# An attention kernel's opening loads: the latent weights' scratch space moved, the queue's order redrawn

## The edit

The scratch space of the transposed w_uq moves out of `sc` and into the two key tiles `KA_ckv` and `KA_v`, whose columns of ones are therefore written later, after wcomb. The 24 pieces of w_in go round the eight homes in another order, and the first eight have one home each; the queue no longer waits for wcomb (`ps_wcomb`) ahead of homes 6 and 7. In the planner, w_out waits for the last piece of w_in and for the index keys (5, 1), the first load of the cached stream waits for w_out, and the first prompt row tile waits for the constants. The homes, which do not change, and then the diff, cut to its core:

```diff
@@ -123,8 +123,10 @@
     cst = sb("cst", [128, 2], F32)
 
     KT = sb("KT", [128, 16, 4, 128], BF16)
-    KA_ckv = sb("KA_ckv", [128, 16, 129], BF16)
-    KA_v = sb("KA_v", [128, 16, 2, 65], BF16)
+    KA_ckv_t = sb("KA_ckv", [128, 2064], BF16)
+    KA_v_t = sb("KA_v", [128, 2080], BF16)
+    KA_ckv = KA_ckv_t[:].rearrange("p (k d) -> p k d", k=16)
+    KA_v = KA_v_t[:].rearrange("p (k g d) -> p k g d", k=16, g=2)
     nkT = sb("nkT", [128, 4, 128], BF16)
     XB = [sb("xb%d" % j, [128, 1024], F32) for j in range(3)]
...
 
-    W_SLOT = [0, 1, 2, 3, 4, 5, 0, 1, 5, 0, 1, 6, 7, 5, 0, 1, 6, 7, 5, 0, 1, 5, 0, 1]
+    W_SLOT = [0, 1, 2, 3, 4, 5, 6, 7, 0, 1, 5, 6, 7, 0, 1, 5, 6, 7, 0, 1, 5, 0, 1, 5]
 
...
             if n == 1:
-                out.append(("PE", ("wcB", 3)))
+                out += [("PE", ("wcB", 3)), ("SP", ("consts",))]
             if n == 2:
                 out.append(("DVE", ("bias", 0)))
...
             if it == 0 and i == S:
-                out += [("DVE", ("cvw", 18)), ("POOL", ("cvw", 21))]
+                out += [("DVE", ("cvw", 20)), ("POOL", ("cvw", 23))]
             return out
...
@@ -577,11 +579,13 @@
             return [("PE", s_)] + ([("PE", ("D", S, s_[1] - 2, 7))] if s_[1] >= 2 else [])
         if k == "wout":
             m = s_[1]
-            return ([("POOL", ("wout", m - 2))] if m >= 2 else [("DVE", ("wuv",))] if m == 1 else []) if en == "SP" else [("SP", s_)]
+            if en == "POOL":
+                return [("SP", s_)]
+            return [("POOL", ("wout", m - 2))] if m >= 2 else [("SP", ("ldw", 23)), ("SP", ("kidx", 5, 1))] + ([("DVE", ("wuv",))] if m == 1 else [])
         if k == "bias":
             return [("POOL", ("wout", 6)), ("POOL", ("wout", 7))] if en == "SP" else [("SP", s_)]
         if k == "load":
-            return {1: [("DVE", ("bias", 1))], 2: [("POOL", ("kidx", 7, 3))]}.get(s_[1], [])
+            return {0: [("SP", ("wout", 7))], 1: [("DVE", ("bias", 1))], 2: [("POOL", ("kidx", 7, 3))]}.get(s_[1], [])
         if k == "wqs":
             return []
...
             return [("ACT", ("wcA", 4)), ("ACT", ("wcA", 5))] + ([("ACT", ("wcB", s_[1] - 2))] if s_[1] >= 2 else [])
         if k == "pad":
-            return [("POOL", s_)] if en == "DVE" else []
+            return [("POOL", s_), ("PE", ("wcB", 3))] if en == "DVE" else []
         if k == "ldw":
             m = w_before(s_[1])
-            return [("PE", ("wcB", 3))] if m is None else [(cv_engine(m), ("cvw", m))] if m >= 8 else []
+            return [(cv_engine(m), ("cvw", m))] if m >= 8 else []
         if k == "cvw":
             return [("SP", ("ldw", s_[1]))] + ([(cv_engine(s_[1]), ("cvw", s_[1] - 2))] if s_[1] >= 10 else [])
...
     target[("wqs",)] = 4.0
-    target[("pad",)] = 10.0
+    target[("pad",)] = 26.0
     spread(target, 5.0, 18.0, *one(*[("wcA", q) for q in range(6)] + [("wcB", q) for q in range(4)]))
...
     wq = [cf[0][:, 0:1024], cf[1][:, 0:1024]]
-    uqT = sc[0:64, 2048:4096].rearrange("p (h j) -> p h j", h=8)
+    uqT = [ka[0:64, 0:2048].bitcast(F32).rearrange("p (h j) -> p h j", h=4) for ka in (KA_ckv_t, KA_v_t)]
     ukT = XB[1][0:64, :].rearrange("p (h c) -> p h c", h=8)
...
             h, jc = 2 * q + j // 2, j % 2
-            last = e.matmul(bank(q % 2)[:, j * 128:(j + 1) * 128], lhsT=uqT[:, h, jc * 128:(jc + 1) * 128], rhs=ukT[:, h, :], start=True, stop=True)
+            last = e.matmul(bank(q % 2)[:, j * 128:(j + 1) * 128], lhsT=uqT[h // 4][:, h % 4, jc * 128:(jc + 1) * 128], rhs=ukT[:, h, :], start=True, stop=True)
         last.then_inc(sig("pe_set", "ps_wcomb", q), 1)
...
@@ -1208,8 +1212,6 @@
             last = it == NITER - 1
             e.memset(two[:, 0, it:it + 1], 2.0 ** -(it + 1))
             e.memset(two[:, 1, it:it + 1], -2.0 ** -(it + 1) if last else -2.0 ** -(it + 2))
-        e.memset(KA_ckv[:, :, 128:129], 1.0)
-        e.memset(KA_v[:, :, :, 64:65], 1.0)
         e.memset(gA[2][:, :, 128:129], 1.0)
         e.memset(gV[2][:, :, :, 64:65], 1.0)
         e.memset(mdiag[:], 0.0).then_inc(sig("dve_set", "mdiag0"), 1)
@@ -1232,6 +1234,9 @@
 
     def dve_pad(ve):
         ve.wait_ge(*at("ppad"))
+        ve.wait_ge(*at("ps_wcomb", 3))
+        ve.e.memset(KA_ckv[:, :, 128:129], 1.0)
+        ve.e.memset(KA_v[:, :, :, 64:65], 1.0)
         ve.e.memset(qpe_b[:, 256:352], 0.0).then_inc(sig("dve_set", "tpad"), 1)
 
...
@@ -1401,8 +1406,6 @@
             if i == S and c in (0, 2, 4, 6):
                 for k in {0: (3,), 2: (2,), 4: (11, 16), 6: (12, 17)}[c]:
                     ve.wait_ge(*at("cv", k))
-                if c >= 4:
-                    ve.wait_ge(*at("ps_wcomb", 3))
             if c == 0 and i != S:
                 if i <= 3:
...
         if i == S:
-            en.wait_ge(*at("cv", 18))
-            en.wait_ge(*at("cv", 21))
+            en.wait_ge(*at("cv", 20))
+            en.wait_ge(*at("cv", 23))
         elif i in (2, 3):
             en.wait_ge(*at("ps_s", unit_no[last_unit_of[(S, "s")]]))
...
         ac.wait_ge(*at("ps_wc_a", q))
-        dst = uqT[:, 2 * q:2 * q + 2, :] if q < 4 else ukT[:, 4 * (q - 4):4 * (q - 3), :]
+        dst = uqT[q // 2][:, 2 * (q % 2):2 * (q % 2) + 2, :] if q < 4 else ukT[:, 4 * (q - 4):4 * (q - 3), :]
         ac.e.activation(out=dst.rearrange("p a b -> p (a b)"), in_=bank(q % 2)[0:64, :], func=AF.Copy).then_inc(sig("act_set", "wc_a", q), 1)
...
             e.dma_start(out=o, in_=i).then_inc(sig("ld_smallw", "smallw", by=16), 16)
         e.dma_start(out=xb("x", S), in_=xs).then_inc(sig("ld_xb%d" % (x_no[("x", S)] % 3), "ld_x", S, by=16), 16)
-        for k in range(6):
+        for k in range(8):
             sp_ldw(sp, k)
         for n in range(4):
             sp_kif(sp, n)
-        for k in range(6, 8):
-            sp_ldw(sp, k)
         e.dma_start(out=wq[0][:, 0:768], in_=d_wuq[0:128, :]).then_inc(sig("ld_wq0", by=16), 16)
         e.dma_start(out=wq[0][:, 768:1024], in_=d_wuk[:, 0:256]).then_inc(sig("ld_wq0", "ld_wq", 0, by=16), 16)
...
@@ -1949,8 +1950,6 @@
         kc, c0 = k % 8, 0
         if w_before(k) is not None:
             sp.wait_ge(*at("cv", w_before(k)))
-        elif W_SLOT[k] >= 6:
-            sp.wait_ge(*at("ps_wcomb", 3))
         for (a, b) in [(1440, 2280)] if k < 8 else [(0, 928)] if k < 16 else [(928, 1440), (2280, 2792)]:
             sp.e.dma_start(out=WST[W_SLOT[k]][:, c0:c0 + b - a], in_=d_win[kc * 128:(kc + 1) * 128, a:b]).then_inc(
                 sig("ld_w%d" % W_SLOT[k], "ld_w", k, by=16), 16)
```

More of the change, by code:

```diff
@@ L346, in parts @@
             return {"SP": 0.2, "POOL": 0.7, "PE": 0.25, kic_engine(s_[2]): 0.5 if s_[2] % 2 == 0 else 0.36}
-        return {"wqs": {"DVE": 2.0}, "wcA": {"PE": 1.1, "ACT": 0.6}, "wcB": {"PE": 1.1, "ACT": 0.6}, "pad": {"POOL": 6.0, "DVE": 0.1},
+        return {"wqs": {"DVE": 2.0}, "wcA": {"PE": 1.1, "ACT": 0.6}, "wcB": {"PE": 1.1, "ACT": 0.6}, "pad": {"POOL": 6.0, "DVE": 0.3},
                 "ldw": {"SP": 0.1}, "wuv": {"DVE": 0.45}, "consts": {"SP": 0.3}, "bw": {"DVE": 0.6}, "mfin": {"DVE": 2.2}, "dfin": {"DVE": 2.2}, "x": {"SP": 0.1}, "y": {"SP": 0.1},
```

## What the kernel has to compute

```python
z = rmsnorm(x, norm_g) @ w_in        # 1024 -> 2792, split into 11 parts
cq = rmsnorm(c_q, q_norm_g); q = einsum('btc,che->bthe', cq, w_uq)
q_nope, q_pe = q[..., :64], rope(q[..., 64:], pos)
q_lat = einsum('bthn,chn->bthc', q_nope, w_uk)       # latent query
# group A: attention over all admissible keys, on the latents
s = (q_lat . ckv + q_pe . kpe) * 96 ** -0.5;  o_lat = softmax(s) @ ckv
# group B: an indexer scores every key, 256 are kept
score = sum_h relu(q_idx_h . k_idx * 64 ** -0.5) * w_idx_h
sel = top_k(score, 256)
o_b = softmax(q_b . k[sel] * 64 ** -0.5 + bias(pos[sel] - pos_q)) @ v[sel]
o_a = einsum('bthc,chv->bthv', o_lat, w_uv)
y = x + concat(o_a * silu(gate_a), o_b * silu(gate_b)) @ w_out; rmsnorm(y)
```

## Where the time went without the edit

| | before |
|---|---|
| median of 3 runs | 1303.47 us |
| lowest, highest | 1303.44, 1334.02 us |
| the profiled execution's own time | 1301.56 us |
| its span (slowest core; fastest) | 1300.0 us (1293.0 us) |
| mean granted clock of the cores | 0.900 to 0.904 |
| PE, DVE, ACT, POOL busy, share of span | 76%, 70%, 74%, 25% |

### Its profile

The page is one execution under the profiler, slowest core; times in us unless marked ns, Lnnn a source line. Parts: engine busy times, 40 slices in busy tenths (PEclk is TensorE's granted clock), DMA queues, the critical chain, the costliest instruction groups (busy, mean ns, idle before and its releaser), DMA issues.

```text
span 1300.0 us, 27715 instructions; the slowest of 8 cores (1293.0 to 1300.0 us)
## 1 busy us (share of the span) xinstructions
PE 992.8 (76%) x7908; PEld 534.3 (41%) x7908; DVE 910.8 (70%) x2196; ACT 963.1 (74%) x1704; POOL 326.9 (25%) x766
## 2 busy tenths in 40 slices
PE   2667600999989877896897888889888888777785
PEld 2423200777755434453444443434344434333332
DVE  5377877334346777877888888888888888786531
ACT  2455666655546576796996989898989998996873
POOL 4584020545311233222222222221221111110100
PEclk9756655999989888998998999999999999998998
DMA  8685000977411201101101010101010101000000
GB/s 250 199 258 144 9 0 5 269 206 193 127 62 46 79 10 57 47 15 54 58 2 57 2 58 14 44 23 36 1 57 4 55 2 57 2 17 2 17 1 17
DMA packets 62867, 83.09 MB, mean 64 GB/s; under 512 B 19328, under 2 KB 39552, under 8 KB 62720
## 3 DMA queue, kind: packets, MB, share of 16 engines
q1 hardware_dynamic: 62720, 81.33, 20.8%
HBM read 68.15 MB, written 13.09 MB: 62 GB/s over the span
## 4 chain that ended last, share of the span: by engine, by line
PE 52%; ACT 16%; issue 14%; DVE 10%; DMA 4%; POOL 2%; SPq 1%; DVEq 0%; ACTq 0%; POOLq 0%
PE psx L864 8%; ACT sb_mb L1760 6%; ACT sb_P L1768 5%; PE psx L957 4%; PE psx L1060 4%; PE psx L1062 4%; PE psx L1109 4%; PE psx L1116 3%; PE psx L1050 3%; PE psx L978 3%; PE psx L1051 3%; DVE sb_sc L1414 2%; PE psx L1087 2%; ACT sb_rr L1746 2%; DVE sb_mb L1478 1%
## 5 line engine op out<-in xcount | busy, mean ns | idle before, releaser
L1768 ACT ACTIVATE sb_P<-psx 128x512 bf16<-128x512 f32 x676 | 418.3, 625 | 116.6 <-PE psx L1036 56.6
L1478 DVE TENSOR_SCALAR_CACHE_REDUCE sb_mb<-sb_sc,sb_bis 128x1664 bf16<-128x1664 f32 (+13 forms) x159 | 243.5, 1532 | 77.6 <-POOL sb_bis L1896 75.3
L1746 ACT ACTIVATE sb_rr<-psx,sb_wabs 128x512 f32<-128x512 f32 (+4 forms) x376 | 252.5, 679 | 37.4 <-DVE sb_sc L1414 16.8
L1414 DVE SCALAR_TENSOR_TENSOR sb_sc<-sb_rr,sb_wsgn,sb_sc 128x512 f32<-128x512 f32 (+4 forms) x329 | 229.7, 698 | 28.9 <-ACT sb_rr L1746 14.7
L1760 ACT ACTIVATE sb_mb<-sb_sc,sb_bis 128x2464 bf16<-128x2464 f32 (+14 forms) x145 | 212.7, 1467 | 37.4 <-DVE sb_bis L1497 34.7
L864 PE MATMUL psx<-sb_w_in_b,sb_hT 128*128 128x512 bf16 (+2 forms) x800 | 187.4, 382 | 16.8 <-DVE sb_sga L1316 3.6
L1109 PE MATMUL psx<-sb_KA_ckv,sb_P 128*128 128x129 bf16 x1088 | 106.1, 222 | 43.7 <-ACT sb_P L1768 40.4
L978 PE MATMUL psx<-sb_KT,sb_qiT 128*128 128x512 bf16 (+3 forms) x304 | 109.7, 363 | 20.0 <-ACT sb_rr L1746 14.8
L1109 PEld LDWEIGHTS psx<-sb_KA_ckv,sb_P 128*128 128x128 bf16 x1088 | 74.3, 98 | 117.0 <-issue 96.1
L864 PEld LDWEIGHTS psx<-sb_w_in_b,sb_hT 128*128 128x128 bf16 x800 | 78.4, 103 | 102.2 <-issue 40.1
L1060 PE MATMUL psx<-sb_qbT,sb_KT 128*128 128x512 bf16 x272 | 108.4, 399 | 9.5 <-DVE sb_mb L1507 5.4
(11 more groups left out here) (236 smaller groups left out, 1862.0 us busy)
## 6 DMA issues: line engine op xcount, KB each, us to landing
sb_xb<-xp SPq DMA_DIRECT2D x32, 512.0 KB, 4.1
y_p<-sb_xb SPq DMA_DIRECT2D x16, 512.0 KB, 2.6
sb_cf<-c_ckv SPq DMA_DIRECT2D x24, 256.0 KB, 3.7
sb_cf<-c_k SPq DMA_DIRECT2D x24, 256.0 KB, 4.2
sb_cf<-c_v SPq DMA_DIRECT2D x24, 256.0 KB, 4.6
sb_cf<-c_kidx SPq DMA_DIRECT2D x18, 128.0 KB, 7.5
sb_cf<-w_out SPq DMA_DIRECT2D x4, 512.0 KB, 7.0
sb_xb<-w_out SPq DMA_DIRECT2D x4, 512.0 KB, 7.7
```

The lines of the kernel that those rows point to most:

```text
L1414: e.scalar_tensor_tensor(out=dst, in0=rr[no % NRR][:, 0:n], scalar=wsgn[:, h:h + 1], in1=dst, op0=ALU.mult, op1=ALU.add).then_inc(sig("dve ...
L1478: e.tensor_scalar(out=t["mb"][:, 0:nd], in0=t["sc"][:, 0:nd], scalar1=bis[:, 0:1], scalar2=None, op0=ALU.is_ge, op1=ALU.add, accum_out=bis ...
L1746: e.activation(out=rr[no % NRR][:, 0:n], in_=w_bank("dot", key)[:, 0:n], func=AF.Relu, scale=wabs[:, h:h + 1]).then_inc(sig("act_idx", "rr ...
L1768: e.activation(out=Pt[no % 3][0:f["nk"], :], in_=bank(no % 2)[0:f["nk"], :], func=AF.Exp).then_inc(sig("act_att", "P", no), 1)
```

## Expected

The prediction took VectorE's accumulation of the indexer's scores and its loads, in the first 155 us, as the bound: -9.5 - 3 + 1 = -11.5 us, so 1303.5 - 11.5 = 1292 us, range 1281 to 1304 us.

## Timing with the edit

Faster: a run takes 0.86% less time than it did.

| | before | after |
|---|---|---|
| median | 1303.46 us (20 runs) | 1290.45 us (20 runs) |
| lowest, highest | 1300.01, 1334.02 us | 1287.23, 1305.41 us |
| ratio after to before | | 0.9914, 95% interval 0.9894 to 0.9935 |
| the profiled execution's own time | 1301.56 us | 1305.41 us |
| spans of cores 0 to 5 | 1293.0 to 1300.0 us | 1277.7 to 1286.1 us |

By the medians the kernel is 13.0 us faster (1.0%); the ratio of 0.9914 stands for 11.2 us (0.9%). In the profiled execution of after, cores 6 and 7 ran the stretch from 1000 to 1200 us at a granted clock of 0.80, the other six at 0.97 to 0.99, and ended some 20 us later than most of these, so a single execution can hide the whole gain.

What follows compares the result with a forecast made beforehand.

Steps and rivals of the forecast that it cites:

- The waiter: Before the bisection: the queue issues a piece of w_in that waits for the combined weights' last matmul, stopping everything behind it.
- One step of the wait: Chunk 2's keys, issued at 43.20 us, land 7.17 us later; VectorE's next instruction, their copy, stands idle for 9.53 us.
- the part of the change credited: Latent weights in the keys' homes let new piece 11 and its neighbours move 9 to 10 us of transfers into the hole.
- the wait of VectorE at the keys: Before the bisection, at the copy of chunk 2's keys: the whole wait goes away, -9.5 us.
- waits for w_in: VectorE's smaller waits for w_in after the wait at the keys: -3 us.
- The term for the tables: VectorE's 3.96 us wait for a table, tables landing near 120 us, may grow a few microseconds; charged +1 us.
- w_out's chain: Two homes wide, behind the keys: four rounds are about 35 us, then a table of 5.19 us.
- The gain reaches the end: Everything after the bisection is one chain starting when it ends, so the full 11.5 us should reach the end.
- the way to the other side: Later tables stop VectorE in scores or bisection for the 9.5 us won and some 7 more, near 1310 us; no separate chance.

## Looking back

### Why the prediction was near in size and wrong about the cause

**The main cause.** One queue issues all loads in order, and before the change it stood still from 24.3 to 40.9 us (core 3) at the first load of the cached stream, which has to wait for the transposes of w_uq and w_uk, while index keys and w_in stood behind it. The change gains 13.0 us (ratio 0.9914) because it puts that load, and w_out with the same wait, behind them, and because what then follows still lands in time. With the change complete but that one load back in its old place in the queue, all other engines' orders untouched, the kernel took 1309.05 us and VectorE stood idle for 19.45 us in one piece.

**The waiter was misnamed.** The prediction said that the queue stopped at a piece of w_in, waiting for the last matmul of the combined weights. That wait exists, but it comes later: the piece goes out at 62.24 us, just after that matmul. The load that ended the stop was in the queue's own timeline (`sb_cf<-c_ckv` at 40.88 us); the diff was read for a removed wait, and the hole in the DMA share was put down to it without asking what the queue issued first behind the hole.

**One step of the wait was read too directly.** The prediction had VectorE idle for 9.53 us before a copy of the keys loaded at 43.20 us. The keys of that copy had come with the opening loads. The copy waited for the last product of the first chunk of scores, and TensorE issues this one behind the transposes of the new keys, for which it had waited 8.39 us. The length is the same; the path goes through GpSimd and TensorE. Behind that idle time TensorE's granted clock was 0.50, the lower of its two levels (1.2 GHz), from 50 to 60 us on all eight cores; in the changed kernel it was 0.61 to 1.00 there. A group of four products took 0.61 us at 0.50 and 0.40 us at the higher level. This may be a part of what the stop costs; no run separates it.

**So the part of the change credited was the wrong one.** The prediction said that the latent weights' new scratch space and the new homes let 9 to 10 us of transfers move into the hole. With the homes, their rotation and the scratch alone the kernel took 1309.46 us, 0.3% slower than before (interval 0.17% to 0.44%), because the queue stopped as before and VectorE had more conversions of w_in to wait for. With the homes of before, the stream's first load and w_out moved back, the first prompt rows left in their early place and the bias tables taken in after the last score, it took 1291.50 us (ratio 0.9881), as fast as the change within the intervals. What the homes do in the change is less well shown. The last piece of w_in is issued at 68 us; with the old homes and the planner's three new waits, at 82 us (core 3; means of the eight cores 70 and 79 us). What stands behind w_in then came late: ScalarE waited 9.1 us for the prompt rows (core 3) and the kernel took 1302.96 us; with the rows early, VectorE waited 7.2 us for a table and it took 1300.99 us. But in these runs a conversion that frees a home of w_in was also held for some 5 us beside GpSimd's memsets on five of the eight cores (last section), and no run parts the two causes.

**The terms of the sum.** The prediction took away 9.5 us for the wait of VectorE at the keys, 3 us for waits for w_in, and added 1 us for the tables: -11.5 us. The wait at the keys did go, but the third chunk of scores, which needed those keys, began only 5.1 us earlier (73.9 to 68.8 us, mean of 8 cores), as the first began 4.3 us later behind more conversions. Summed over 40 us to the bisection's first count, VectorE's idle time fell from 31.3 to 15.0 us: waits for TensorE by 5.9, for w_in by 4.2, for the tables by 3.1, for ScalarE by 2.9 us. Against this VectorE had some 4.3 us more work left at 40 us, which leaves the 12.0 us by which the bisection begins sooner. The term for the tables had the wrong sign: w_out's chain took 39.8 us from its first issue at 72.1 to the tables' at 111.9 (35 us had been reckoned), yet VectorE came to the table later in its order, and the wait shrank from 4.0 to 0.9 us. That -11.5 us lies so near is therefore in part luck: the sum had no term for the late start or for ScalarE, took too much for the keys, and gave the tables the wrong sign.

**What held.** The gain reaches the end: 12.0 us at the bisection's first count, 11.9 us at the first load behind the bisection, 13.0 us in the time. The stop of VectorE at a late table, named as the way to the other side, did not come in the change; it came, with 7.2 us, in the run with the old homes and early rows. The 1.5 us by which the sum was short lie inside the interval of the ratio (0.9894 to 0.9935, 8.5 to 13.8 us of gain).

### What to carry to other kernels

For a queue that issues in order, find for each hole in the transfers the first thing issued behind it and read that load's wait in the source; a wait that the diff happens to remove is only a candidate. Where a planner fixes the order, each run-time wait that it does not know of can put a load too early and stop all behind it: here the planner had no dependency of the stream's first load or of w_out on the transposes. Removing such a stop pays only if the loads that come behind it still land before the in-order engines reach their users: with the homes of before, 17 us of stop removed gave 2 us, and 14 us once the prompt rows and the tables were also out of the way. And look at what the moved work now runs beside: with the hole gone, conversions came to lie beside memsets that they had missed before, and took some microseconds longer.

### What the runs showed of the hardware

A conversion on VectorE was held while GpSimd wrote memsets. The same instruction on the same tiles took 0.85 us when it ended before them and 5.27 us when they ran beside it. TensorE then waited for what VectorE writes next (first block, last line). VectorE and GpSimd, first in the run with the three waits and the old homes, then in the one with the rows early (core 3):

```profile
33.80 5.27 DVE L1179 TENSOR_SCALAR sb_w_in_b<-sb_KT,sb_normg_t 128x928 bf16<-128x928 f32 x1 [2.59 <-DMA sb_KT<-w_in]
...
40.42 0.61 PE L990 MATMUL psx<-sb_KT,sb_qiT 64*32 64x512 bf16 x4 [8.23 <-DVE sb_qiT L1360]
```

```profile
34.05 2.73 POOL L1813 MEMSET sb_qbT<- 128x1024 bf16 x3
36.72 1.85 POOL L1813 MEMSET sb_qpeT<- 128x1024 bf16 x2
```

```profile
33.57 0.85 DVE L1179 TENSOR_SCALAR sb_w_in_b<-sb_KT,sb_normg_t 128x928 bf16<-128x928 f32 x1 [2.42 <-DMA sb_KT<-w_in]
```

```profile
34.84 2.72 POOL L1813 MEMSET sb_qbT<- 128x1024 bf16 x3
```

The conversion ends at 39.07 us, half a microsecond behind the memsets. The Trainium skill (GPSIMD Engine Reference, Specifications) says that GpSimd's interfaces to SBUF are shared with VectorE, with contention beside VectorE instructions in a 2-port mode or with two SBUF inputs. These rows agree that GpSimd's work can hold VectorE up; no run here shows in which mode the conversion ran. Not every VectorE instruction is held: in the kernel before, a copy out of PSUM took its usual 0.43 us and a step of the scores, which reads two SBUF tiles, its usual 0.75 us beside the same memsets (core 3, at 33.95 and 37.81 us).

It costs time, by the profiled executions. In the three runs with the old homes and the stream's load moved back (the one with all three waits, the one with the rows early, the one with the tables late) the conversion was held, for 4.6 to 5.5 us, on five of the eight cores each, and took 0.7 to 1.0 us on the other three, where it ended before the first memset began. Where it was held, the first chunk of scores began 4 to 5 us later, the bisection's first count came 5.5, 5.4 and 6.6 us later in the mean (161.3 against 155.8, 152.7 against 147.3, 145.4 against 138.8 us), and the queue, whose next pieces of w_in wait for that conversion, stood for 7 to 8 us. In the kernel before, the conversion ended before the memsets on all eight cores. In the changed kernel the memsets begin between 49.7 and 54.2 us, and there two narrower conversions (128x512) together took 2.6 to 6.0 us on all eight cores, where such a pair took 0.9 to 1.8 us apart from memsets. So the change pays for this too. No run moved the memsets away from the conversions, in either kernel; on the three cores without a hold, the run with the tables late reached the first count 4.3 us before the changed kernel (138.8 against 143.1 us).
